# Mean square of a group norm: two fp32 products of two passes, or one sum in rounded part and rest with two one-pass products

**Trace summary.** One profiled execution on the slowest core, in us unless ns is written; L12 is line 12 of the kernel. 1 busy time (PEld: TensorE's weight loads), 2 busy tenths in 40 slices (PEclk: granted clock), 3 DMA queues, 4 the chain that ended last, 5 costly groups with the idle time before them and its releaser, 6 DMA issues.

```text
span 3064.6 us, 63882 instructions
## 1 busy us (share of the span) xinstructions
PE 3039.0 (99%) x23164; PEld 2991.6 (98%) x23164; DVE 2175.7 (71%) x3629; ACT 1460.0 (48%) x2244; POOL 548.1 (18%) x1122
## 2 busy tenths in 40 slices
PE   9999999999999999999999999999999999999998
PEld 8999999999999999999999999999999999999998
DVE  8666767777446776568999788787777764677754
ACT  6344345444334444455555455444554443444443
POOL 0111112111001111112444233234311100011110
PEclk9999999999999999999999999999999999999999
DMA  6455454444454444555656555565444444544454
GB/s 239 175 186 195 160 185 164 164 164 160 158 176 165 164 164 160 165 188 180 218 202 223 208 200 201 195 220 200 161 165 164 164 151 164 179 164 164 151 172 144
DMA packets 92705, 545.94 MB, mean 178 GB/s; under 512 B 11832, under 2 KB 12672, under 8 KB 45584
## 3 DMA queue, kind: packets, MB, share of 16 engines
q1 hardware_dynamic: 73744, 469.34, 44.1%
q0 software_dynamic: 18816, 74.62, 6.6%
HBM read 510.92 MB, written 32.99 MB: 177 GB/s over the span
## 4 chain that ended last, share of the span: by engine, by line
PE 96%; DVE 1%; DMA 1%; ACT 0%; SPq 0%; issue 0%; POOL 0%; DVEq 0%; ACTq 0%
PE ps L479 30%; PE ps L481 30%; PE ps L480 30%; PE ps L488 6%; PE ps L509 1%; DMA w_raw<-wa_in_in 1%; DVE w_lo L1260 0%; DMA ssm_s_out<-b_s 0%; DMA b_s<-b_s_in 0%; DVE x L1872 0%; DVE rstd L1281 0%; DVE b_dec L1769 0%; SPq L387 0%; SPq L392 0%; SPq L414 0%
## 5 line engine op out<-in xcount | busy, mean ns | idle before, releaser
L479 PE MATMUL ps<-hn_hi,w_hi 128*128 128x288 f32 x4864 | 1448.1, 298 | 2.4 <-DVE w_lo L1260 2.4
L480 PE MATMUL ps<-hn_lo,w_hi 128*128 128x288 f32 x4864 | 1434.8, 295 | 0.0
L481 PE MATMUL ps<-hn_hi,w_lo 128*128 128x288 f32 x4864 | 1430.5, 294 | 0.0
L1260 DVE TENSOR_TENSOR w_lo<-w_raw,w_hi 128x1024 fp32r<-128x1024 f32 x960 | 1125.4, 1183 | 378.4 <-ACT w_hi L846 285.1
L479 PEld LDWEIGHTS ps<-hn_hi,w_hi 128*128 128x128 f32 x4864 | 911.7, 187 | 10.3 <-issue 5.5
L481 PEld LDWEIGHTS ps<-hn_hi,w_lo 128*128 128x128 f32 x4864 | 915.9, 188 | 0.0
L480 PEld LDWEIGHTS ps<-hn_lo,w_hi 128*128 128x128 f32 x4864 | 913.5, 188 | 1.2
L846 ACT ACTIVATE w_hi<-w_raw 128x1024 fp32r<-128x1024 f32 x479 | 507.3, 1059 | 549.3 <-PE ps L481 526.5
L851 ACT ACTIVATE w_hi<-w_raw 128x1024 fp32r<-128x1024 f32 (+1 forms) x480 | 444.5, 926 | 485.7 <-PE ps L481 470.6
L479 PE MATMUL ps<-act_hi,w_hi 128*128 128x288 f32 x1408 | 416.7, 296 | 0.0
L480 PE MATMUL ps<-act_lo,w_hi 128*128 128x288 f32 x1408 | 415.4, 295 | 0.0
(11 more groups left out here) (321 smaller groups left out, 3222.8 us busy)
## 6 DMA issues: line engine op xcount, KB each, us to landing
w_raw<-wf_up_in SPq DMA_DIRECT2D x176, 1024.0 KB, 4.8
w_raw<-wf_down_in SPq DMA_DIRECT2D x128, 704.0 KB, 4.1
w_raw<-wb_in_in SPq DMA_DIRECT2D x80, 1024.0 KB, 4.9
w_raw<-wa_in_in SPq DMA_DIRECT2D x46, 1024.0 KB, 4.8
w_raw<-wb_out_in SPq DMA_DIRECT2D x32, 1024.0 KB, 5.1
w_raw<-wa_out_in SPq DMA_DIRECT2D x16, 1024.0 KB, 4.8
b_sT<-b_sT_in POOLq DMA_DIRECT2D x32, 512.0 KB, 4.7
b_s<-b_s_in POOLq DMA_DIRECT2D x32, 512.0 KB, 3.9
```

Source lines behind the costliest of these rows:

```text
L479: nc.tensor.matmul(out, w_hi[:, s, col], hi[:, t, :], start=first and k == 0, stop=False)
L480: nc.tensor.matmul(out, w_hi[:, s, col], lo[:, t, :], start=False, stop=False)
L481: m = nc.tensor.matmul(out, w_lo[:, s, col], hi[:, t, :], start=False, stop=end)
L1260: TT(w_lo[:, s, cols], w_raw[:, s, cols], w_hi[:, s, cols].bitcast(F32), ALU.subtract).then_inc(w_low, 1)
```

**Starting point.**

- time, median of 3 runs: 3064.22 us (3063.7 to 3064.29)
- the profiled execution: time, span: 3066.25 us, 3064.6 us
- busy: TensorE products (PE): 3039.0 us, 99%
- busy: VectorE (DVE): 2175.7 us, 71%
- busy: ScalarE (ACT): 1460.0 us, 48%
- busy: GpSimd (POOL): 548.1 us, 18%
- granted TensorE clock: 0.997 of full speed
- chain that ended last, share of PE: 96%

**Task.**

```python
def _gated_group_rmsnorm(y, z, w):
    g = y * jax.nn.silu(z)
    g = g.reshape(y.shape[:-1] + (B_GROUPS, B_DINNER // B_GROUPS))
    g = g * lax.rsqrt(jnp.mean(g * g, axis=-1, keepdims=True) + EPS)
    return g.reshape(y.shape) * w

y = _gated_group_rmsnorm(y.reshape(Bn, L, B_DINNER), z.astype(F32), norm_w.astype(F32))
return y.astype(h.dtype) @ w_out
```

**Modification.** The fourth square is added to the other three by VectorE (`b_sum`), ScalarE copies the sum to the rounded type (`b_sum_high`), VectorE subtracts the rounded part to get the rest (`b_sum_low`), and TensorE multiplies both by a rounded copy of `mean_mat`, `b_mean`, made once. The parts are kept in tiles of `b_out_hi` and `b_out_lo` that the norm fills later. All of `b_sum`, `b_sum_high` and `b_sum_low` stand in slot 9 of each engine's program, and behind the loop for the last group.

```diff
--- before.py
+++ after.py
@@ -249,6 +249,7 @@
             b_sT = sb("b_sT", [P, NB, P], F32, st)
             b_s = sb("b_s", [P, NB, P], F32, st)
             b_sp = sb("b_sp", [P, P], F32, st)
+            b_mean = sb("b_mean", [P, P], F32R, st)
             b_old = sb("b_old", [P, 6, NB * 3], F32, st)
             b_new = sb("b_new", [P, 6, (1 + NB) * 3], F32, st)
             b_pad = sb("b_pad", [P, 2, BP], F32, st)
@@ -335,6 +336,7 @@
             "b_wts", "b_xwr"))
         gb_faded, gb_spread, b_cmr, b_yraw, b_ysr, b_gsum = map(sem, (
             "gb_faded", "gb_spread", "b_cmr", "b_yraw", "b_ysr", "b_gsum"))
+        b_gshigh, b_gslow = map(sem, ("b_gshigh", "b_gslow"))
         b_yst, b_decayed, b_sadd, b_spr, b_yg, b_gsq, b_gms, b_groot, b_gn, b_ghi, b_glo = map(sem, (
             "b_yst", "b_decayed", "b_sadd", "b_spr", "b_yg", "b_gsq", "b_gms", "b_groot", "b_gn", "b_ghi",
             "b_glo"))
@@ -755,11 +757,11 @@
                     mm(ps[:, M3, 0:P], b_xw[:, 0, :], b_bt[:, 0, :], True, False)
                     mm(ps[:, M3, 0:P], b_xw[:, 1, :], b_bt[:, 1, :], False, True).then_inc(b_yst, 1)
                 if j == 9:
-                    wait(pe, b_gsum, u.plus(1).times(2))
                     wait(pe, b_yg, u.plus(1).times(4))
-                    mm(ps[:, M2, 0:T], mean_mat[:], b_io[:, p, 2, :], True, False)
-                    wait(pe, b_gsq, u.plus(1).times(4))
-                    mm(ps[:, M2, 0:T], mean_mat[:], b_io[:, p, 5, :], False, True).then_inc(b_gms, 1)
+                    wait(pe, b_gshigh, u.plus(1))
+                    mm(ps[:, M2, 0:T], b_mean[:], b_out_hi[:, b_place(u.base), :], True, False)
+                    wait(pe, b_gslow, u.plus(1))
+                    mm(ps[:, M2, 0:T], b_mean[:], b_out_lo[:, b_place(u.base), :], False, True).then_inc(b_gms, 1)
 
             def b_group(u, p, c, mixed, outs=None):
 
@@ -1122,6 +1124,7 @@
 
             def gate_columns_b():
                 act.wait_ge(gb_turned, 1)
+                A(b_mean[:], mean_mat[:], ACT.Copy)
                 for n, col in enumerate((b_nac, b_dtc, b_end)):
                     src = ps[:, M1 if n < 2 else M2, 192 * (n % 2):192 * (n % 2) + 192].rearrange(
                         "p (b g h) -> p g b h", b=3, g=B_GROUPS)
@@ -1200,6 +1203,11 @@
                     wait(act, b_yg, n.plus(1))
                     A(b_io[:, p, 2 + k, :], b_io[:, p, 6 + k, :], ACT.Square).then_inc(b_gsq, 1)
 
+            def b_sum_high(u, p):
+                wait(act, b_gms, u)
+                wait(act, b_gsum, u.plus(1).times(3))
+                A(b_out_hi[:, b_place(u.base), :], b_io[:, p, 2, :], ACT.Copy).then_inc(b_gshigh, 1)
+
             def b_norm_root(u):
                 wait(act, b_gms, u.plus(1))
                 A(b_r[:], ps[:, M2, 0:T], ACT.Sqrt, bias=eps[:, 0:1]).then_inc(b_groot, 1)
@@ -1218,6 +1226,8 @@
                     if u.base > 1:
                         b_norm_tiles(u.plus(-2), p, NORM_SLOTS.get(j, ()))
                     split_back(cj.plus(2))
+                    if mixed is not None and j == 9:
+                        b_sum_high(mixed, 1 - p)
                     b_first_tap(u, p, j)
                     if outs and with_out(p, j):
                         split(cj.plus(3))
@@ -1242,6 +1252,7 @@
                     split(Count(C_BIN + 96 + j + 2))
                 if j < 9:
                     b_mix(Count(7), 1, j + 1)
+            b_sum_high(Count(7), 1)
             b_norm_root(Count(7))
             b_norm_tiles(Count(7), 1)
             out_part(Count(C_BIN + 104), ED_BIN + 3 * KT, 3 * KT, 3)
@@ -1787,6 +1798,16 @@
                     if k < 3:
                         samples_low(n.plus(1))
 
+            def b_sum(u, p):
+                wait(dve, b_gsq, u.plus(1).times(4))
+                wait(dve, b_gsum, u.times(3).plus(2))
+                TT(b_io[:, p, 2, :], b_io[:, p, 2, :], b_io[:, p, 5, :], ALU.add).then_inc(b_gsum, 1)
+
+            def b_sum_low(u, p):
+                wait(dve, b_gsum, u.plus(1).times(3))
+                wait(dve, b_gshigh, u.plus(1))
+                TT(b_out_lo[:, b_place(u.base), :], b_io[:, p, 2, :], b_out_hi[:, b_place(u.base), :].bitcast(F32), ALU.subtract).then_inc(b_gslow, 1)
+
             def b_norm_root(u):
                 wait(dve, b_groot, u.plus(1))
                 b_link(u, 5, V.reciprocal(b_r[:], b_r[:]))
@@ -1811,6 +1832,8 @@
                     normed = NORM_SLOTS.get(j, ()) if u.base > 1 else ()
                     b_norm_scale(u.plus(-2), p, normed)
                     front(cj.plus(2))
+                    if mixed is not None and j == 9:
+                        b_sum(mixed, 1 - p)
                     if j > 0:
                         b_silu_of(u, p, j - 1)
                     b_norm_low(u.plus(-2), p, normed)
@@ -1824,6 +1847,8 @@
                         b_mix(mixed, 1 - p, j + 1)
                     if not out:
                         back(cj.plus(2))
+                    if mixed is not None and j == 9:
+                        b_sum_low(mixed, 1 - p)
                     if mixes and even:
                         b_weights(mixed, j + 1)
                     if mixes and j == 0:
@@ -1860,6 +1885,8 @@
                     b_mix(Count(7), 1, 1)
                 if j % 2 == 0:
                     b_outputs(Count(7), 1, j + 1)
+            b_sum(Count(7), 1)
+            b_sum_low(Count(7), 1)
             b_norm_root(Count(7))
             b_norm_scale(Count(7), 1)
             b_norm_low(Count(7), 1)
@@ -2071,7 +2098,7 @@
                     pool.dma_start(o["ssm_s"][n.value], b_s[:]).then_inc(b_s_out, 16)
                     if k in (1, 2):
                         until(b_gsq, n.plus(1))
-                        until(b_gsum, u.times(2).plus(k - 1))
+                        until(b_gsum, u.times(3).plus(k - 1))
                         G.tensor_tensor(b_io[:, p, 2, :], b_io[:, p, 2, :], b_io[:, p, 2 + k, :], ALU.add).then_inc(b_gsum, 1)
                     until(b_spr, n.plus(1))
                     pool.dma_start(o["ssm_p"][n.value], b_sp[:]).then_inc(b_sp_out, 16)
```

**Forecast.** TensorE, 99% busy, was taken to bound the kernel everywhere. To 3064.2 us the prediction added 18.2 us for seven groups and 2 us for the last, about 3084.5 us, between 3079 and 3091.

**Outcome.** Slower: a run takes 0.78% more time than it did.

The kernel after takes 3089.08 us, median of 4 runs (3087.27 to 3091.35), against 3064.26 us before: 24.8 us more, ratio 1.0078 with a 95% interval of 1.0067 to 1.0090. It is slower by 0.8%, clear of the scatter.

What follows compares the result with a forecast made beforehand.

Steps and rivals of the forecast that it cites:

- a wait of TensorE at the mean: Slot 9, seven groups: rest of the sum made behind the back half, so next chunk starts 2.6 us later, 18.2 us.
- The last group: Behind the loop: sum, rounding and rest, about 0.45 us each, follow VectorE's state additions; some 2 us more.
- The groups with an output chunk: Slot 9 of two groups: the same back half stands before the rest, behind the output chunk, so the loss is alike.
- The step that ScalarE rounds the sum only when TensorE comes to the mean: Slot 9: ScalarE rounds back half and sum only once chunk c's last product is done; back half takes 1.06 us.
- The saving: At each group's mean: two one-pass products take about 0.26 us against 0.76 us; 0.5 us a group, 4 us in all.
- The way to the other side: Slot 9: back half in hand earlier, rest made before the chunk's end, only 4 us saved shows, 3060 us; faster 0.03.

**Why the prediction was right.**

The forecast was 3084.5 us, between 3079 and 3091; 3089.08 us was measured, and one of the four runs, 3091.35 us, lies above the range. The mechanism that was forecast, a wait of TensorE at the mean, was right, and the sum lacked one term. In what follows a group is one of the mixer's 8 groups of channels, done in ten slots; a chunk is one 128x2048 block of weights, whose 48 products TensorE does in a row, one chunk to a slot; its rounding is made in a front and a back half; the sum of squares is rounded by ScalarE, and VectorE subtracts to get the rest; and the gap is the time from the start of a chunk's last product to the start of the next chunk's first, with the mean between them.

- **The main cause** is the place of the new operations in the programs of ScalarE and VectorE. In the last of a group's ten slots they stand behind the back half of a chunk two ahead, which waits for the last product of the chunk that TensorE is at, and that is when TensorE comes to the mean. TensorE then stands: the gap was 3.30 to 3.52 us in seven groups, against 0.89 us before. The prediction put 2.6 us a group, 18.2 us, on this; the traces show 17.6 us. With the same arithmetic put ahead of the back half on both engines the kernel took 3069.1 us, against 3065.1 us for the kernel before: of 24.8 us lost, 4.0 are left. With nothing but a wait for that back half added to the kernel before, it took 3086.55 us, 21.5 us more.
- **The last group**: some 2 us were forecast for a chain behind VectorE's state additions; the gap there, counted from the state products ahead of the mean, grew by 1.8 us (2.47 to 4.30).
- **The groups with an output chunk** (a chunk of the output projection between the present chunk and the mean) were said to lose alike: they lost 2.4 and 2.6 us. The step that ScalarE rounds the sum only when TensorE comes to the mean did not hold in these two, where the sum was rounded in time; VectorE's place alone made the loss, a wait of 2.64 us. With VectorE's part alone put ahead of the back half (3075.8 us in all) it was gone there, and the gap was 0.40 us.
- **The saving** of 0.5 us a group by one-pass products is there, but can be seen only where the operands are ready: with the operations moved ahead on both engines, the two groups with an output chunk had gaps of 0.40 us, 0.49 less than before. The prediction's largest saving, 4 us, could not have shown as a gain by more than 0.13%. It left out a smaller one: the chunk behind the mean takes 6.25 us behind one-pass products at full clock, 6.47 behind fp32 ones.
- **The missing term** is the clock. The sum took the wait to cost its own length and the next chunk to run as before. After six of the seven waits TensorE was granted half its clock for a while; 13 to 25 products ran about 0.24 us apart instead of 0.13, and the chunks behind the eight means together took 8.1 us longer than before. With 22 filler products put into each wait, so that TensorE was kept at work at gaps of about the same length, the first seven stretches at half clock were gone and the kernel took 3082.9 us, 6.2 us less (7.0 less when each is taken against the kernel before as measured with it). That the range held for the median is luck in part: it was wide enough for a term that was forgotten. The Trainium skill, "TensorE: Matmul & The Clock Gate", section "What's actually happening", says that the throttled state is the default and that activity releases it. The run with fillers agrees, with the next chunk at 0.13 us a product.
- **The way to the other side**, 3060 us if the operands were ready by the chunk's end, is not reached even with the operations moved ahead. In three groups VectorE is full and comes to the sum only as the chunk ends (in the first, 0.11 us before its last product starts), in two more it comes 0.57 us before, which is still too late for the chain, so gaps of 1.27 to 2.02 us stay; and the longer chain in the last group stays too.

What stays open: which of equal waits is followed by half clock. A wait of 2.40 us in the kernel before was followed by it in two of seven groups, the change's waits (two, of 1.57 and 0.8 to 1.05 us with one product between, or one of 2.64 us) in six of seven; no run here tells what decides it. It may be part of the spread of the times after (3087.27 to 3091.35 us, at mean granted clocks of 0.994 to 0.992 of full speed), but only one of these executions was traced, and the kernel before has a spread of its own, 3063.4 to 3068.8 us in the 15 runs beside the experiments.

**What to carry to other kernels.**

A cheaper product on the engine that sets the end is worth its saving only if its operands are ready when that engine comes to it: follow each new operation to what stands ahead of it in its own engine's program, and ask what event releases that. If it is the end of the very work that ought to hide it, the whole chain lands on the critical path; here moving two calls a few lines up, with the same arithmetic, left 4.0 of the 24.8 us. To a wait of TensorE add what the products behind it lose, and read the granted clock and the distance of the starts there, since a slow engine counts as a busy one.

**What the runs showed of the hardware.**

TensorE's clock fell behind waits of 1.6 to 2.6 us in a stretch that is otherwise dense, and then 13 to 25 products of the chunk behind ran at 1.2 GHz, 0.24 us apart instead of 0.13. How often it fell: behind gaps of 1.27 to 2.02 us (the operations moved ahead on both engines) in none of five groups, behind gaps of 2.58 us (moved ahead on VectorE alone) in two of five, behind gaps of 3.55 to 4.37 us with one wait of 2.40 us (the wait alone, in the kernel before) in two of seven, behind the change's gaps of 3.30 to 3.52 us in six of seven. 22 products of no use in each wait made the gaps of the first seven groups 0.7 us longer in all and the chunks behind them 10.0 us shorter.

Two fp32 products of 128x288 took 0.76 us of TensorE's time, from the start of the first to that of the next chunk; two one-pass products with their operands ready took 0.27 us. And an engine at half clock counts as busy: 17 products in 3.6 us and 29 in 3.6 us both read as 3.60 us.
